# Nineteen of 36 modulation slabs: the sum over eight chunks on VectorE in f32, then eight one-column matmuls a slab

**Profile.** One profiled execution on the slowest core, in us unless ns is written; L12 is line 12 of the kernel. 1 busy time (PEld: TensorE's weight loads), 2 busy tenths in 40 slices (PEclk: granted clock), 3 DMA queues, 4 the chain that ended last, 5 costly groups with the idle time before them and its releaser, 6 DMA issues.

```text
span 1371.8 us, 17819 instructions; the slowest of 8 cores (1363.8 to 1371.8 us)
## 1 busy us (share of the span) xinstructions
PE 1227.7 (89%) x6753; PEld 576.7 (42%) x6870; DVE 434.9 (32%) x653; ACT 421.6 (31%) x601; POOL 105.9 (8%) x162
## 2 busy tenths in 40 slices
PE   0697999998678678998899999999998999999999
PEld 0243444444233234443444444444444544444444
DVE  0231212247773573521112343211234244211111
ACT  2441111137565864611111233111134245111100
POOL 1200000012201010011000000100000000100000
PEclk9898999999898689999999999999998899999999
DMA  9899745415232456379984305997613504995011
GB/s 180 177 167 171 116 86 92 93 13 115 62 66 53 79 94 123 62 122 171 171 153 78 59 1 86 168 174 142 121 32 123 93 4 72 166 169 97 8 59 57
DMA packets 27939, 139.79 MB, mean 102 GB/s; under 512 B 5072, under 2 KB 5328, under 8 KB 15952
## 3 DMA queue, kind: packets, MB, share of 16 engines
q0 software_dynamic: 22096, 121.12, 51.9%
q1 hardware_dynamic: 5760, 17.52, 3.7%
HBM read 251.33 MB, written 8.40 MB: 189 GB/s over the span
## 4 chain that ended last, share of the span: by engine, by line
PE 78%; DMA 8%; DVE 5%; ACT 5%; issue 4%; POOL 1%; DVEq 0%; ACTq 0%; POOLq 0%; SPq 0%
PE pp L355 42%; PE pp L421 22%; DMA RING<-wada 7%; PE pp L443 4%; PE pp L686 2%; PE pp L365 2%; ACT SCR L748 2%; PE pp L504 1%; PE pp L579 1%; ACT H L748 1%; PE pp L564 1%; DVE WD L979 1%; PE pp L567 1%; ACT WD L748 1%; PE pp L376 1%
## 5 line engine op out<-in xcount | busy, mean ns | idle before, releaser
L355 PE MATMUL pp<-H,RING 128*128 128x512 bf16 x2879 | 645.4, 383 | 20.5 <-ACT H L748 15.5
L355 PEld LDWEIGHTS pp<-H,RING 128*128 128x128 bf16 x2944 | 288.7, 99 | 368.9 <-issue 32.9
L748 ACT ACTIVATE SCR<-pp 128x512 f32<-128x512 f32 (+2 forms) x230 | 154.3, 673 | 557.2 <-PE pp L355 495.4
L421 PE MATMUL pp<-HID,WD 128*128 128x512 bf16 x1377 | 303.9, 379 | 1.8
L979 DVE TENSOR_TENSOR HID<-SCR,pp 128x512 bf16<-128x512 f32 x176 | 121.0, 687 | 474.0 <-PE pp L355 466.2
L421 PEld LDWEIGHTS pp<-HID,WD 128*128 128x128 bf16 x1408 | 137.1, 98 | 164.3
L982 DVE SCALAR_TENSOR_TENSOR X<-pp,COEF,X 128x512 f32<-128x512 f32 x96 | 72.1, 751 | 252.1 <-PE pp L421 221.0
L748 ACT ACTIVATE SCR<-X 128x512 bf16<-128x512 f32 (+1 forms) x96 | 58.8, 626 | 223.4 <-DVE X L982 194.4
L365 PE MATMUL pp<-SC,RING 128*128 128x1 bf16 x1152 | 34.6, 164 | 65.4 <-DMA RING<-wada 53.4
L748 ACT ACTIVATE H<-SCR,MOD,COEF 128x512 bf16<-128x512 f32 x96 | 71.7, 804 | 7.3 <-DVE SCR L979 7.2
L979 DVE TENSOR_TENSOR SCR<-X,SCR 128x512 f32<-128x512 f32 x96 | 62.3, 686 | 29.8 <-ACT SCR L748 29.7
(11 more groups left out here) (87 smaller groups left out, 561.5 us busy)
## 6 DMA issues: line engine op xcount, KB each, us to landing
RING<-wgu POOLq DMA_DIRECT2D x44, 1024.0 KB, 16.6
RING<-wada POOLq DMA_DIRECT2D x36, 1024.0 KB, 12.2
WD<-wdn POOLq DMA_DIRECT2D x44, 512.0 KB, 24.2
RING<-win POOLq DMA_DIRECT2D x5, 1024.0 KB, 8.9
X<-xin SPq DMA_DIRECT2D x2, 2048.0 KB, 12.8
RING<-wout POOLq DMA_DIRECT2D x4, 1024.0 KB, 9.1
yout<-X SPq DMA_DIRECT2D x16, 256.0 KB, 2.0
RING<-btab POOLq DMA_DIRECT2D x4, 896.0 KB, 8.2
```

The lines of the kernel that those rows point to most:

```text
L355: ins = e.matmul(out, wv[:, k, cols], H[:, k, tk(t)], start=k == 0, stop=k == 7)
L421: ins = e.matmul(PS[4 + g % 2], WD[:, f, d * 128:(d + 1) * 128], HID[:, f, tk(t)], start=f == 0, stop=f == NF - 1)
L748: return e.activation(out=out, in_=in_, func=func, **kw)
```

**Starting point.**

| | before |
|---|---|
| time, median of 3 runs | 1377.87 us (1376.58 to 1380.94) |
| profiled execution: its time, span of its slowest core | 1373.46 us, 1371.8 us |
| spans of the cores | 1363.8 to 1371.8 us |
| TensorE busy | 1227.7 us (89%) |
| VectorE busy | 434.9 us (32%) |
| ScalarE busy | 421.6 us (31%) |
| chain that ended last | PE 78%, DMA 8%, DVE 5%, ACT 5%, issue 4% |
| VectorE's product into HID, 128x512 | 176 times, mean 687 ns |
| slab loads (RING<-wada), 36, from issue to landing | median 12.2 us |
| TensorE waiting for slab loads | 53.4 us in 8 waits |

**Reference program.**

```python
s_cond = jax.nn.silu(cond)                                  # 1024 values on a core
for l in range(2):
    mod = (s_cond @ w_ada[l] + b_ada[l]).reshape(-1, 9, 1024)   # w_ada[l]: 1024 x 9216
    hh = modulate(rms_norm(x, g[0]), mod[:, 0], mod[:, 1])      # h * (1 + scale) + shift
    x = x + 0.5 * mod[:, 2] * swiglu(hh, ffn1_gate[l], ffn1_up[l], ffn1_down[l])
    hh = modulate(rms_norm(x, g[1]), mod[:, 3], mod[:, 4])
    x = x + mod[:, 5] * mixer_l(hh)                             # l = 0: attention and RG-LRU, l = 1: DFT
    hh = modulate(rms_norm(x, g[2]), mod[:, 6], mod[:, 7])
    x = x + 0.5 * mod[:, 8] * swiglu(hh, ffn2_gate[l], ffn2_up[l], ffn2_down[l])
```

**Patch.** Nineteen slabs (2 among the pairs of feed-forward 0, 6 and 2 in feed-forward 1, 5 and 2 in feed-forward 2, 2 in feed-forward 3) are computed on VectorE first: each of the 8 chunks of 128 x 512 is multiplied by its column of SiLU(cond) in f32 and added up in ADV. The sum is split into two bf16 parts, ADH and ADL, and TensorE adds each over the partitions with a column of ones: 4 x 2 matmuls of one column, six pairs (or four down groups) after the position at which VectorE begins. Two chunks go with a pair, three with a down group. The ring slot is now given up when VectorE has read the last chunk, and the order in which slots are reused follows. The other 17 slabs are as before.

```diff
+ADAV = [ls for fi in range(4) for ls in [ADA_GU[fi][p] for p in sorted(ADA_GU[fi])]
+        + ([ADA_DN[fi][p] for p in sorted(ADA_DN[fi])] if fi in (1, 2) else [])]
...
-          2: {8: (1, 8), 16: (1, 9), 24: (1, 6), 32: (1, 7), 38: (1, 10)},
+          2: {8: (1, 8), 16: (1, 9), 24: (1, 6), 32: (1, 7), 36: (1, 10)},
...
-          1: {2: (1, 4), 5: (1, 5)},
-          2: {2: (1, 11), 5: (1, 14)},
+          1: {0: (1, 4), 3: (1, 5)},
+          2: {0: (1, 11), 3: (1, 14)},
...
+def ffn_done(fi):
+    at = {("f", fi, i): max(POS[fi][f, t] for f in (2 * i, 2 * i + 1) for t in range(2)) for i in range(NG)}
+    at.update({("a",) + ls: p + 4.5 for p, ls in ADA_GU[fi].items()})
+    at.update({("a",) + ls: NP + d for d, ls in ADA_DN[fi].items()})
+    return sorted(at, key=lambda use: at[use])
...
-DONE = ada_uses(ADA_PRO) + ffn_uses(0) + MIX_DONE + ffn_uses(1) + ffn_uses(2) + FOU_LOADS + ffn_uses(3)
+DONE = ada_uses(ADA_PRO) + ffn_done(0) + MIX_DONE + ffn_done(1) + ffn_done(2) + FOU_LOADS + ffn_done(3)
...
+        if use[0] == "a" and use[1:] in ADAV:
+            return s_adv, 10 * ADAV.index(use[1:]) + 8
         if use[0] == "a":
             return s_adam, ADA_N[use[1:]] + 1
...
+        def ada_sum(l, s):                                  # TensorE
+            q.wait_ge(s_adv, 10 * ADAV.index((l, s)) + 10)
+            q.wait_ge(s_adad, ADA_N[l, s])
+            for cc in range(4):
+                e.matmul(PS[7][:, cc:cc + 1], ADH[:, cc * 128:(cc + 1) * 128], ONESB[:, 0:1], start=True, stop=False)
+                ins = e.matmul(PS[7][:, cc:cc + 1], ADL[:, cc * 128:(cc + 1) * 128], ONESB[:, 0:1], start=False, stop=True)
+            ins.then_inc(s_adam, 1)
...
-                if p in ADA_GU[fi]:
+                if p - 6 in ADA_GU[fi]:
                     q.wait_ge(s_rs, 2 * b1 + 1)
-                    ada(*ADA_GU[fi][p])
+                    ada_sum(*ADA_GU[fi][p - 6])
...
-                        if t == 0 and d in ADA_DN[fi]:
+                        if t == 0 and fi == 0 and d in ADA_DN[fi]:
                             ada(*ADA_DN[fi][d])
+                        if t == 0 and fi > 0 and d - 4 in ADA_DN[fi]:
+                            ada_sum(*ADA_DN[fi][d - 4])
...
+        def ada_add(l, s, k0, k1):                          # VectorE
+            v = 10 * ADAV.index((l, s))
+            use = ("a", l, s)
+            if k0 == 0:
+                q.wait_ge(s_ring[SLOT[use]], FULL[use])
+                q.wait_ge(s_asu, 3)
+            for k in range(k0, k1):
+                q.wait_ge(s_adv, v + k)
+                w = slab(use)[:, k, :]
+                if k == 0:
+                    ts(ADV, w, SCF[:, 0:1], None, ALU.mult, None).then_inc(s_adv, 1)
+                else:
+                    stt(ADV, w, SCF[:, k:k + 1], ADV, ALU.mult, ALU.add).then_inc(s_adv, 1)
+
+        def ada_parts(l, s):
+            v = 10 * ADAV.index((l, s))
+            q.wait_ge(s_adv, v + 8)
+            q.wait_ge(s_adam, ADA_N[l, s])
+            q.wait_ge(s_ss, SS_END[NORM[l, 0 if s < 16 else 2]])
+            e.tensor_copy(out=ADH, in_=ADV).then_inc(s_adv, 1)
+            q.wait_ge(s_adv, v + 9)
+            tt_(ADL, ADV, ADH, ALU.subtract).then_inc(s_adv, 1)
...
             for p in range(n + 2, NP):
                 hidden(fi, p)
-                if p in ADA_GU[fi]:
-                    ada(*ADA_GU[fi][p])
+                for p0, ls in ADA_GU[fi].items():
+                    if p0 <= p < p0 + 4:
+                        ada_add(*ls, 2 * (p - p0), 2 * (p - p0) + 2)
+                    if p == p0 + 4:
+                        ada_parts(*ls)
+                    if p == p0 + 6:
+                        ada(*ls)
```

More of the change, by code:

```diff
@@ L193, in build @@
     SC = sb("SC", [128, 8], BF16)
+    SCF = sb("SCF", [128, 8], F32)
     MOD = sb("MOD", [128, 2, 9, 8], F32)
@@ L222, in build @@
     SG = [view(scr, 18 + 2 * i, [512], F32) for i in range(2)]
+    ADV, ADH, ADL = view(scr, 26.25, [512], F32), view(scr, 28.25, [512], BF16), view(scr, 7, [512], BF16)
     XCB = [view(scr, 2 * i, [T], BF16) for i in range(2)]
@@ L302, in build @@
     s_dsu, s_asu, s_one = sem("dve_setup"), sem("act_setup"), sem("v_ones")
-    s_adam, s_adad, s_coef = sem("ada_mm"), sem("ada_mod"), sem("coef")
+    s_adam, s_adad, s_adv, s_coef = sem("ada_mm"), sem("ada_mod"), sem("ada_sum"), sem("coef")
     s_sq, s_sqa, s_ss, s_rs, s_tm, s_h = sem("nm_sq"), sem("nm_add"), sem("nm_ss"), sem("nm_rs"), sem("nm_tm"), sem("nm_h")
@@ L718, in mixer1 @@
             out_proj(1)
-        q.wait_ge(s_asu, 3)
+        q.wait_ge(s_asu, 4)
         for ls in ADA_PRO:
@@ L960, in act_program @@
         act(SM[:, 32:40], SM[:, 24:32], AF.Ln).then_inc(s_asu, 1)
+        act(SCF[:], par("cond", 0, 8), AF.Silu).then_inc(s_asu, 1)
         act(SC[:], par("cond", 0, 8), AF.Silu).then_inc(s_asu, 1)
@@ L1081, in ffn @@
                             added(nb + t, 7)
+                        if t == 0 and fi > 0:
+                            for d0, ls in ADA_DN[fi].items():
+                                if d0 <= d < d0 + 3:
+                                    ada_add(*ls, 3 * (d - d0), min(8, 3 * (d - d0) + 3))
+                                if d == d0 + 2:
+                                    ada_parts(*ls)
+                                if d == d0 + 4:
+                                    ada(*ls)
                         if t == 1 and d in (1, 2):
```

**Outcome.** The kernel now needs 1.2% less time.

| | before | after |
|---|---|---|
| time, median of 5 runs | 1378.68 us | 1362.51 us |
| ratio, 95% interval | | 0.9878 (0.9864 to 0.9893) |
| profiled execution: its time, span of its slowest core | 1373.46 us, 1371.8 us | 1363.25 us, 1361.4 us |
| VectorE busy | 434.9 us | 555.5 us |
| matmuls in the 36 slabs | 1152 | 544 + 152 |

The kernel became 1.2% faster, 16 to 17 us by the repeated runs.

A forecast was written before the change was run, and what follows sets the result against it. The prediction took TensorE to bound the feed-forwards, except where a slab's load is late. Its terms, 9 us from fewer matmuls and 8 us from moved waits, made 17 us: 1377.9 - 17 = 1361 us, from 1351 to 1373.

The forecast's parts named there:

- 0.6 us a slab: All nineteen slabs: 24 of 32 matmuls leaving TensorE's queue save about 0.6 us each, 11 us, some 9 after transfer-bound slabs.
- 8 us of waits and slow matmuls back: Feed-forward 1: VectorE waits for late slabs instead of TensorE, so most of 9.0 + 3 us returns, say 8 us.
- counted the wait for nothing gained and nothing lost: Feed-forward 0: TensorE needs the next weight load two pairs later, landing behind the slab, so nothing of 9.21 us counts.
- VectorE keeps up: VectorE: about 0.75 us a chunk, 130 us in all; 2.2 us of work in a pair of 3.4 us.
- strongest way to a slower kernel: Feed-forward 1: longer-held ring slots start weight loads up to 12 us later, giving 1383 us; slower by over 0.3% had 0.08.

**Why the prediction was right: both savings were there, near their sizes, and one stage lost where nothing was counted.**

The measured outcome, 16 to 17 us less, has two causes. The larger is that 24 of 32 one-column matmuls a slab left TensorE's queue. With only that done to the old kernel (8 of 32 matmuls kept, the sum over six chunks left out) the ratio to before was 0.9938, 8.5 us. The other is that TensorE no longer stops at a slab whose load is late. With that alone (the slabs among the pairs multiplied three pairs later, VectorE adding nothing) the ratio was 0.9965, 4.8 us; with VectorE's sums in place and 32 matmuls a slab issued again it was 0.995, 6.9 us. The two savings, 8.5 and 4.8 us, make 13.3 of the 16.8 us; the intervals (2.7, 1.8 and 2.0 us either way) just cover the rest. Part of it is what the two do together: in the pairs of feed-forward 2 they gave 1.8 and 0.4 us alone and 3.7 us in the change.

- Forecast 1361 us, from 1351 to 1373; measured 1362.51 us. That it came within 2 us is partly luck: the stage that lost 2.8 us was not foreseen, and the profiled executions account for only 10.4 us of the 16.8.
- The forecast took 0.6 us a slab, 11 us in all, and 9 us after what the transfers take back. Right in size, 7 to 10 us measured, by the removal alone and by putting the matmuls back. A slab went from 0.80 to 0.21 us in TensorE's queue: 32 matmuls against 8, 25 ns each. The Trainium skill's page "TensorE: Matmul & The Clock Gate" (Wait — 56ns, not 53.3ns?) says that matmuls never start closer than about 25 ns however few columns they have. These two rows agree with it. It fell unevenly, though. The four slabs among the down groups gave 0.6 us each, and the five of feed-forward 2 took 3.0 us more when their 32 matmuls were put back into the changed kernel. The six slabs of feed-forward 1, shortened with nothing else changed, gave 1.6 us of their 3.5, and in the changed kernel they gave nothing: its pairs took 164.7 us with 32 matmuls and 164.8 us with 8. There the DMA engines' busy share was 1.02 to 1.04 from 600 to 640 us before the change, and TensorE, coming earlier, waited longer: 6.15 us where it had waited 4.63 us, and 10.7 against 8.6 us in that stage on the mean of eight cores.
- In feed-forward 1 it expected 8 us of waits and slow matmuls back, since VectorE would do the waiting. The reason was right, the size a little large. The pairs of that stage gave 5.8 us with the slabs moved later and nothing else, 6.8 us with VectorE's sums and 32 matmuls, and 6.7 us in the change. With the 32 matmuls the waits, on the mean of eight cores, fell from 8.6 to 5.1 us, and most of the other 3.3 us must be matmuls that no longer ran slowly: after the two old waits of over 4 us, 94 matmuls took 22.2 and 23.1 us instead of 20.7. In the change the waits are back at 8.2 us (8.5 us in four waits on core 0), since the 3.5 us saved in the queue turned into waiting; but three of the four are 1.55 us or shorter, and behind them 48 matmuls took 10.52 us, as behind none, and 80 took 17.43 us.
- In feed-forward 0 it counted the wait for nothing gained and nothing lost. It lost 2.8 us, on the mean of eight cores. With its two slabs put back on TensorE that stage fell from 172.2 to 169.2 us, and with the slabs only moved later on TensorE it took 172.2 us too, so VectorE's work is not the cause. The step that failed is that TensorE's wait there merely moves to the next weights. Before, on core 0 (line 365 is the slab, 355 the gate and up matmuls):

```profile
116.42 0.99 PE L365 MATMUL pp<-SC,RING 128*128 128x1 bf16 x32 [7.64 <-DMA RING<-wada]
117.28 4.99 PE L355 MATMUL pp<-H,RING 128*128 128x512 bf16 x16
123.58 17.43 PE L355 MATMUL pp<-H,RING 128*128 128x512 bf16 x80 [1.31 <-DMA RING<-wgu]
```

TensorE stopped at the slab, then ran the last pair that it had weights for partly at the slow clock (16 matmuls in 4.99 us), and this slowness lay inside the time in which the next weights were landing. Only two of eight cores still waited for weights after that pair, so how much of it was hidden on the others is not shown. After, core 0 ran that pair first, stood 12.1 us in one piece, and the slow matmuls came behind the weights' arrival, on the path: 80 matmuls took 19.39 us instead of 17.43 us. That is about half of it. The 80 matmuls also began later: on the six cores whose records are complete in both traces, 73.5 us after the stage's start against 71.7 us. The next slab's load was now issued while those weights were under way, at 113 to 116 us instead of 122 to 128 us, and may have taken part of their bandwidth; this was only argued.

- It held that VectorE keeps up. Right: 749 ns a chunk, 120 us more in all, and 5% of the chain of waits as before. With VectorE doing all of it and TensorE's matmul count restored, the kernel was still 6.9 us faster than before.
- Its strongest way to a slower kernel was that ring slots are held longer, so that the next weights start late. The mechanism is there, at a small size: GpSimd stood 15.4 us until VectorE freed a slot at 672 us, and the next weights that TensorE waited for, at 691.9 us, were 1.55 us late. What the longer hold costs by itself was not isolated.

**What to carry to other kernels.**

A product of one vector with a matrix that sits in TensorE's queue costs by its number of one-column matmuls, 25 ns each here; where VectorE has idle time, summing the chunks there first cuts the count. Before counting such a saving, ask of each stage whether TensorE or the transfers bound it: in a transfer-bound stage the saved time comes back as a longer wait at the next load. Let an engine with slack do the waiting for a late load only if the busy engine has something else to run meanwhile; where the very next thing that it needs is late too, one long stop at the end can be worse than an earlier one whose slow restart lies under the next transfer.

**What the runs showed of the hardware.**

What the restart after a stop costs depends on the stop's length. After stops of 1.46 and 1.55 us the gate and up matmuls ran at once at 216 to 219 ns each. After 2.33 us (8 of 32 matmuls, all else as before) 128 took 29.47 us instead of 27.79 us. After 5.00 us, 80 took 18.95 us, and after 12.13 us, 19.39 us, where 17.43 us is the full-speed time. The same was read from all cores of the six kernels, for each stop directly before at least 48 gate and up matmuls. Stops up to 2.01 us cost nothing. Those from 4.0 to 13.7 us all cost, 1.3 to 3.2 us each, and the loss does not grow with the stop. Of the nine stops between, five cost and four did not (2.04 us cost 1.7 us, 3.36 us nothing). The profile shows the granted clock falling in such a stretch, 0.91 before and 0.85 after on core 0 in the 40 us around the stop of feed-forward 0 (0.83 to 0.91 and 0.83 to 0.87 over the eight cores; in both rows: us, busy time of each engine, clock, DMA share, GB/s):

```profile
90.00:130.00 40.00, 31.05 (x166) 13.97 (x164) 5.66 (x9) 5.32 (x9) 2.65 (x5) 0.91 1.03 172
```

```profile
90.00:130.00 40.00, 27.87 (x125) 12.15 (x123) 8.06 (x12) 4.33 (x8) 2.12 (x4) 0.85 1.03 168
```

The slow matmuls start 0.43 us apart, twice the 0.216 us of the others, which is the lower of the engine's two clocks (1.2 against 2.4 GHz). Who gains from moving a wait should therefore count the restart and where it falls, beside the wait.
